# Diagonal 16x16 blocks of a triangular inverse by substitution on VectorE, the turn reordered, and a row of cumulated decays broadcast by a transfer

**Profile.** One profiled execution on the slowest core, in us unless ns is written; L12 is line 12 of the kernel. 1 busy time (PEld: TensorE's weight loads), 2 busy tenths in 40 slices (PEclk: granted clock), 3 DMA queues, 4 the chain that ended last, 5 costly groups with the idle time before them and its releaser, 6 DMA issues. The chain is left out here.

```text
span 2416.5 us, 37410 instructions
## 1 busy us (share of the span) xinstructions
PE 2153.3 (89%) x11546; PEld 1749.1 (72%) x11546; DVE 1531.0 (63%) x2561; ACT 1135.2 (47%) x1829; POOL 380.2 (16%) x364
## 2 busy tenths in 40 slices
PE   5999999999979999999999599956999999999940
PEld 4887888878858878878788388845777776676630
DVE  5574666646665746666466366775777767666647
ACT  5454444444454444444444322313666655555546
POOL 0201102011002011020010000002333322232210
PEclk9999999999989999999999799977999999999975
DMA  3101101011021011010110444425999999999959
GB/s 111 42 27 44 37 18 53 18 41 39 22 90 39 27 36 38 24 45 27 36 44 9 169 161 144 148 104 228 361 368 357 359 371 359 357 356 348 346 222 369
DMA packets 96412, 362.33 MB, mean 150 GB/s; under 512 B 18480, under 2 KB 34992, under 8 KB 71728
## 3 DMA queue, kind: packets, MB, share of 16 engines
q1 hardware_dynamic: 68656, 293.59, 33.5%
q0 software_dynamic: 20736, 41.99, 4.5%
q10 hardware_dynamic: 6912, 25.17, 2.6%
HBM read 327.12 MB, written 67.11 MB: 163 GB/s over the span
## 5 line engine op out<-in xcount | busy, mean ns | idle before, releaser
L907 PE MATMUL ps<-hT_hi,W_hi 128*128 128x512 f32 x1024 | 417.5, 408 | 15.1 <-issue 15.1
L909 PE MATMUL ps<-hT_hi,W_lo 128*128 128x512 f32 x1024 | 403.4, 394 | 3.3 <-issue 3.2
L908 PE MATMUL ps<-hT_lo,W_hi 128*128 128x512 f32 x1024 | 401.8, 392 | 0.0
L1761 DVE TENSOR_TENSOR e_w_lo<-e_wgu,e_w_hi 128x1024 fp32r<-128x1024 f32 x192 | 229.6, 1222 | 143.8 <-ACT e_w_hi L1707 137.5
L1707 ACT ACTIVATE e_w_hi<-e_wgu 128x1024 fp32r<-128x1024 f32 x192 | 197.2, 1056 | 192.2 <-DMA e_wgu<-in_w_up 122.6
L1824 PE MATMUL e_gu<-e_w_hi,e_x_hi 128*128 128x512 f32 x512 | 227.8, 445 | 9.0 <-DVE e_x_lo L1768 9.0
L907 PEld LDWEIGHTS ps<-hT_hi,W_hi 128*128 128x128 f32 x1024 | 194.6, 190 | 53.6 <-issue 20.0
L909 PEld LDWEIGHTS ps<-hT_hi,W_lo 128*128 128x128 f32 x1024 | 193.8, 189 | 47.7 <-issue 6.6
L908 PEld LDWEIGHTS ps<-hT_lo,W_hi 128*128 128x128 f32 x1024 | 194.9, 190 | 34.2
L1826 PE MATMUL e_gu<-e_w_hi,e_x_lo 128*128 128x512 f32 x512 | 202.6, 396 | 0.0
L1825 PE MATMUL e_gu<-e_w_lo,e_x_hi 128*128 128x512 f32 x512 | 201.4, 393 | 0.0
(11 more groups left out here) (366 smaller groups left out, 4330.4 us busy)
## 6 DMA issues: line engine op xcount, KB each, us to landing
e_wgu<-in_w_gate SPq DMA_DIRECT2D x48, 1024.0 KB, 9.1
e_wgu<-in_w_up SPq DMA_DIRECT2D x48, 1024.0 KB, 20.9
e_wd<-in_w_down SPq DMA_DIRECT2D x48, 1024.0 KB, 15.8
W<-in_w_proj SPq DMA_DIRECT2D x65, 512.0 KB, 3.6
k_wgu<-in_w_gate SPq DMA_DIRECT2D x16, 1024.0 KB, 8.9
k_wgu<-in_w_up SPq DMA_DIRECT2D x16, 1024.0 KB, 20.8
k_wd<-in_w_down SPq DMA_DIRECT2D x16, 1024.0 KB, 15.5
c_y<-tmp_y SPq DMA_DIRECT2D x16, 1024.0 KB, 14.9
```

The lines of the kernel that those rows point to most:

```text
L907: mm(out, l_hi, r_hi, start=(k == 0), stop=False)
L908: mm(out, l_hi, r_lo, start=False, stop=False)
L909: return mm(out, l_lo, r_hi, start=False, stop=(k == KD - 1))
L1761: V.tensor_tensor(by_gate(part_of(w_lo, q)), raw_part(i, q), by_gate(part_of(w_hi, q)).bitcast(F32), ALU.subtract).then_inc(E["wlo"], 1)
```

**Timings so far.**

| what | us |
|---|---|
| time, median of three runs | 2415.83 |
| profiled execution: its own time | 2418.17 |
| profiled execution: its span | 2416.5 |
| TensorE busy (PE) | 2153.3 (89% of the span) |
| VectorE busy (DVE) | 1531.0 (63%) |
| ScalarE busy (ACT) | 1135.2 (47%) |
| PE busy in 300 to 500 us, in the trunk | 189.91 of 200 |
| DVE busy in the same stretch | 124.11 of 200 |
| ACT busy in the same stretch | 88.94 of 200 |

**Computes.**

```python
gc = jnp.cumsum(to_chunks(g), axis=-1)
diff = gc[..., :, None] - gc[..., None, :]
dec = jnp.where(incl, jnp.exp(jnp.where(incl, diff, 0.0)), 0.0)
kk = jnp.einsum('nbhtk,nbhsk->nbhts', kc, kc)
a_mat = jnp.where(strict, bc[..., :, None] * kk * dec, 0.0)
rhs = jnp.concatenate([kc * (bc * jnp.exp(gc))[..., None], vc * bc[..., None]], axis=-1)
sol = lax.linalg.triangular_solve(a_mat, rhs, left_side=True, lower=True, unit_diagonal=True)
```

**Modification.** The first three levels of the inverse go: the 16x16 diagonal blocks of `AT_` are written to DRAM by eight transfers, read back by eight more, each block's 256 numbers to all of its 16 partitions, and inverted by VectorE in 15 steps of a product and a sum; `solve` starts at level 3. The row copy `GR` of the cumulated decay is no longer eight products with `UI`, but a transfer from a small table in DRAM. Projections are reordered: `Z` goes from third place to just before `solve(3)`, `Gk` and half of `Gv` go ahead, and `KT` and `KK` with them; `split(7)`, the preparation of the last weight block, moves from before the inverse to within it on both engines.

```diff
@@ SyncE, in each turn @@
                         load(head, b)
+                        if b == 2:
+                            t.wait_last("zg")
+                            sp.wait_ge(N.sem["grw"], half * 16 + 16)
+                            t.hold()
+                            sp.dma_start(c4(GB), a["grow"].rearrange("(c h) t -> h c t", h=HEADS)[bass.ds(head, 1)]
+                                         .rearrange("h c t -> (h c) t").partition_broadcast(P)).then_inc(S.sem["gb"], 16)
+                    t.wait("at", NG)
+                    t.hold()
+                    for b in range(P // BLK):
+                        sp.dma_start(a["diag"][b].rearrange("(c k i) -> k c i", k=BLK, i=BLK),
+                                     c4(AT_[b * BLK:(b + 1) * BLK])[:, :, b * BLK:(b + 1) * BLK])\
+                            .then_inc(S.sem["diagw"], 16)
+                    t.wait("diagw", 16 * (P // BLK))
+                    t.hold()
+                    for b in range(P // BLK):
+                        sp.dma_start(B_[b * BLK:(b + 1) * BLK], a["diag"][b].partition_broadcast(BLK))\
+                            .then_inc(S.sem["diagr"], 16)
                     t.wait("wlo", 8)
                     t.hold()
                     with sp.If(head < HEADS - 1):
@@ ScalarE @@
                     use(TANH_EXP)
                     copies(1, "rawv", raw["v"][:, HALO + GRP:HALO + HALF], bank_at[("Gv", 1)][:], need="pGV")
                     first_tap(2)
-                    for l in range(4):
-                        solve_out(l)
+                    split(7)
                     t.wait("conv", 9)
                     t.done(A(tmp["v"], conv["v"], ACT.Tanh, scale=0.5), "thc")
+                    project_out("Z", "thZ", H["lf"], ACT.Tanh, scale=0.5)
+                    solve_out(3)
+                    split(8)
                     solve_out(4)
-                    split(8)
                     solve_out(5)
@@ VectorE @@
                     split(6)
-                    conv_silu(0)
-                    for j in range(1, TAPS):
-                        conv_tap(1, j)
...
-                    conv_silu(1)
-                    split(7)
+                    t.done(V.memset(Y_[:], 0.0), "eye")
+                    t.done(V.tensor_copy(XC, cst[:, C_UNIT:C_UNIT + BLK].unsqueeze(1).to_broadcast([P, NC, BLK])), "xc")
...
+                    for j in range(1, TAPS):
+                        conv_tap(2, j)
+                    t.wait("diagr", 16 * P // BLK)
+                    bv = B_[:].rearrange("p (c n) -> p c n", c=NC)
+                    t.done(V.memset(bv[:, :, 0:BLK * BLK:BLK + 1], 1.0), "ones")
+                    t.wait("ones", 1)
+                    t.wait("xc", 1)
+                    for i in range(1, BLK):
+                        if i > 1:
+                            t.wait("sr", i - 1)
+                        t.done(V.tensor_tensor(XM[:, :, 0:i + 1], XC[:, :, 0:i + 1], bv[:, :, i:(i + 1) * BLK:BLK],
+                                               ALU.mult), "sm")
+                        t.wait("sm", i)
+                        t.done(V.tensor_reduce(XC[:, :, i], XM[:, :, 0:i + 1], AX.X, ALU.add), "sr")
+                    t.wait("sr", BLK - 1)
...
+                    for g in range(NG):
+                        t.hold()
+                        t.done(V.copy_predicated(gs(Y_, g).rearrange("p (c b i) -> p c b i", c=CPG, i=BLK), mk,
+                                                 XC[:, g * CPG:(g + 1) * CPG].unsqueeze(2)
+                                                 .to_broadcast([P, CPG, P // BLK, BLK])), "xy")
                         t.wait("xy", g + 1)
                         t.done(V.transpose(gs(X_, g), gs(Y_, g)), "yt")
...
+                    conv_silu(2)
+                    for g in range(NG):
+                        silu(g, "zh", H["zh"], H["lf"], "Z")
+                    solve_merge(3)
+                    for g in range(NG):
+                        t.wait("pQK", g + 1)
+                        t.done(V.tensor_tensor(gs(QKD, g), bank_at[("QK", g)][:], gs(DECT, g), ALU.mult), "qkd")
+                    split(7)
+                    solve_merge(4)
...
+                    solve_merge(5)
+                    split(8)
@@ TensorE @@
-                    for g in range(NG):
-                        project(5, "Gk", g, "rawk")
-                    t.wait("init", 1)
-                    for g in range(NG):
-                        out = job(("GR", g), "dm", g + 1)
-                        for c in range(CPG):
-                            last = mm(ck(out, c), ck(GB, g * CPG + c), UI, start=True, stop=True)
-                        t.done(last, "pGR")
+                    project(5, "Gv", 0, "rawv")
+                    t.wait("c2", 2)
+                    turned("KT", "kdec", conv["k"])
+                    products("KK", "at", conv["k"], conv["k"])
                     t.wait("att", 10)
...
-                    project(6, "Gv", 0, "rawv")
-
+                    project(5, "Gv", 1, "rawv")
                     for g in range(NG):
                         t.wait("sqh", g + 1)
                         t.done(mm(job(("NH", g), "lnh", g + 1)[:], ones, gs(H["kh"], g), start=True, stop=True), "pNH")
-                    t.wait("c2", 2)
-                    turned("KT", "kdec", conv["k"])
-                    project(6, "Gv", 1, "rawv")
-                    products("KK", "at", conv["k"], conv["k"])
                     products("QK", "qkd", conv["k"], conv["q"])
-                    for l in range(5):
-                        solve(l)
+                    for g in range(NG):
+                        project(6, "Z", g, "zh")
+                    solve(3)
                     t.wait("c2", 3)
                     turned("VT", "rv", conv["v"])
+                    solve(4)
                     solve(5)
```

More of the change, by code:

```diff
@@ L54 @@
 SOLVE_LEVELS = (1, 2, 4, 8, 16, 32, 64)
+BLK = 16
+WEIGHT_ORDER = (0, 1, 3, 4, 5, 6, 2, 7)
 C_ID, C_UI, C_ONE, C_SCAN = 0, 128, 256, 384
@@ L59 @@
 COL_EPS, COL_EPS4, COL_LNHQ, COL_GO, COL_HALF, COL_1P5 = range(6)
-C_TRUNK = C_COL + 6
+C_UNIT = C_COL + 6
+C_TRUNK = C_UNIT + BLK
 C_US = C_TRUNK
@@ L68 @@
 M_SOL = 0
+M_BLK = 0
 M_SOLT = M_SOL + 7 * 64
@@ L81, in constant_tables @@
     c[:, C_ONE:C_ONE + P] = 1.0
+    c[:, C_UNIT:C_UNIT + BLK] = i[:, None] % BLK == np.arange(BLK)[None, :]
     c[:, C_SCAN:C_SCAN + HALF] = (np.arange(HALF) % P != 0)[None, :]
@@ L98, in constant_tables @@
         m[:, M_SOLT + l * 64:M_SOLT + (l + 1) * 64] = i[:, None] // h == late[None, :] // h - 1
+    m[:, M_BLK:M_BLK + P] = i[:, None] // BLK == i[None, :] // BLK
     m[:, M_ATTF:M_ATTF + P] = (i[:, None] // 8 == i[None, :] // 8) & (i[:, None] <= i[None, :])
@@ L109, in psum_banks @@
         [(("P", l, 1), None)] + [(("X" if l < 5 else "Y", l, g), None) for g in range(NG)]
[L110 to L113, removed]
+    jobs = pair("F", "Q", "VF") + level(0) + level(1) + pair("Gq") + level(2) + level(3) + pair("V")
+    jobs += pair("Gk", "KL", "AF", "DS") + [(("Gv", 0), None)] + pair("KT", "KK")
+    jobs += [(("OH", g), 6 + g) for g in range(NG)] + [(("Gv", 1), None)] + pair("NH")
     jobs += [(("QK", g), 6 + g) for g in range(NG)]
-    for l in range(5):
-        jobs += solve(l)
-    jobs += pair("VT") + solve(5) + pair("WT")
+    jobs += pair("Z") + solve(3) + pair("VT") + solve(4) + solve(5) + pair("WT")
     jobs += [(("OG", g), 6 + g) for g in range(NG)] + [(("Gz", g), 4 + g) for g in range(NG)]
@@ L188, in trunk @@
         H = {n: sb("h_" + n, HALF) for n in
-             ("kh", "cum", "qh", "zh", "v", "d0", "d1", "e0", "e1", "m0", "m1", "att", "qe", "kl", "o", "lf")}
+             ("kh", "cum", "qh", "zh", "v", "d0", "d1", "e1", "m1", "att", "qe", "kl", "o", "lf")}
+        EM = sb("h_e0m0", 2, HALF)
+        H["e0"], H["m0"] = EM[:, 0, :], EM[:, 1, :]
+        B_ = EM[:].rearrange("p g n -> p (g n)")
         SH = sb("SH", NC + 1, P)
@@ L213, in trunk @@
         VN = sb("VN", 2, P)
+        GROW = VN[0:NC * HEADS, 0, :]
+        XC, XM = (VN[:, i, :].rearrange("p (c i) -> p c i", i=BLK) for i in range(2))
         HALOS = sb("HALOS", HEADS, 3, HALO)
@@ L286, in trunk @@
             conv=9, thc=3, c2=3, sqc=2, ksq=2, kss=2, kw=4, kln=1, khr=1, zg=2, dm=2, dx=2, dec=2,
-            pKK=2, at=2, xy=2, eye=2, yt=10, pP=12, P=12, pX=10, X=10, pXT=2, XT=2, pY=2, Y=2,
+            pKK=2, at=2, eye=1, xc=1, diagw=16 * P // BLK, diagr=16 * P // BLK, ones=1, sm=BLK - 1, sr=BLK - 1, xy=2, yt=4,
+            pP=6, P=6, pX=4, X=4, pXT=2, XT=2, pY=2, Y=2,
             pKT=2, rk=2, kdec=2, pVT=2, rv=2, pWT=2, nw=2, pQK=2, qkd=2, qg=2,
@@ L313, in load @@
             def load(head, b):
-                sp.dma_start(W[:], a["w_proj"][bass.ds(head, 1), :, b].rearrange("h p k c -> p (h k) c"))\
+                sp.dma_start(W[:], a["w_proj"][bass.ds(head, 1), :, WEIGHT_ORDER[b]].rearrange("h p k c -> p (h k) c"))\
                     .then_inc(S.sem["w"], 16)
@@ L320, in _ @@
             with sp.Fori(0, NHALF) as half:
```

(119 more changed lines are left out.)

13 lines of the change are left out of this document (2 added, 11 removed).

**After the run.** Run time went up by 3.4%.

The changed kernel takes 2494.36 us (median of four runs, 2491.41 to 2514.63) against 2416.07 us for the kernel before in the same comparison: a ratio of 1.034 over all runs (1.032 by the two medians), with a 95% interval of 1.0282 to 1.0398. By the medians that is some 78 us more, or about 10 us for each of the eight turns. The products that the change removes are gone, and the kernel is slower all the same.

A forecast was written before the change was run, and what follows sets the result against it. TensorE, 95% busy, was taken to bound the trunk's eight turns; two waits nearly use up the 12.9 us saved and the clock costs 1 to 3, so 0 to 3 us lost a turn, some 12 in all: 2427 us, range 2375 to 2470.

The forecast's parts named there:

- The products that go: TensorE's inverse: three levels at 3.7 us and eight row products at 0.23 us go, saving 12.9 us a turn.
- First wait, for the substitution: TensorE ahead of solve(3), reached at about 101 us of the turn: idles 5 to 6 us until VectorE has finished.
- The walk: Program order: VectorE's substitution starts after the taps of v, behind ScalarE's norm of the other head, about 97 us in.
- the small operations: VectorE's substitution: 30 dependent operations at 0.20 us and a gap, about 0.26 us each, take 7.8 us.
- Whether the transfers fit: Diagonal blocks out to DRAM and back: some 15 us available, weight blocks land in 3.6 us, so expected to fit.
- Second wait, for the weight block: ScalarE's split(8) ahead of solve_out(4): block fetched near 115 us, 3.6 us landing, 1.1 us copy; solve(4)'s copy 5 to 6 us late.
- The slow clock: TensorE products after the two added pauses a turn: lower clock, costing 1 to 3 us a turn.
- The other side: Block for split(8) arrives in time, or substitution starts earlier: 5 us a turn kept, about 2375 us; faster given 0.36.
- the merge of level 4: In the inverse: comes at about 121.5 us of the turn, before at 122 us, so the saving is nearly used up.

**Why the prediction was right in its direction and wrong in its size.**

The prediction said 2427 us, in a range of 2375 to 2470, slower rather than faster. The measured time is 2494.36 us. The direction and the places of the loss were right; the size was not, and the time lies outside the range. The step that failed most is the price of the slow clock behind the two new pauses, put at 1 to 3 us a turn and measured at 6.2; the first pause, put at 5 to 6 us and measured at 8.6, comes next.

**The main cause.** Each turn saves about 12 us of products and pays about 21.5 us for two new pauses of TensorE. The sum closes with four kernels. With both pauses taken away (VectorE's small operations left out, one copy of ScalarE moved) a turn takes 139.05 us, against 150.94 before the change: 11.9 us saved. With the pauses kept but filled by idle products, so that the clock stays at 1.00, it takes 154.31 us: 15.3 us for the two waits, as the list of waits has it (8.6 and 6.7). With the pauses as they are it takes 160.53 us: 6.2 us more for products at half the clock. 15.3 + 6.2 - 11.9 = 9.6 us a turn, 77 us over eight turns, and 78 us were measured. In the first pause TensorE waits for VectorE's substitution, the 15 dependent steps that invert the 16x16 blocks: TensorE reached level 3 at 322.90 us of the trace and VectorE was done at 331.4. The second pause comes from program order: ScalarE's copy of the next head's weight block stood ahead of its copies for level 4 of the inverse, and that block could be fetched only once VectorE had finished the weight block before it, a step that the change had moved into the inverse. With that one ScalarE call moved behind the inverse the kernel took 2400.32 us, 0.9909 of the time before the change.

**The products that go.** The prediction took 3.7 us for each of three levels and 0.23 us for each of eight more products, 12.9 us a turn. With both pauses gone 11.9 us showed, and 12.6 in the six of eight turns whose clock stayed at 1.00 through the inverse. The term was right within 0.3 us.

**First wait, for the substitution.** The prediction put it at 5 to 6 us; it was 8.6. TensorE reached level 3 of the inverse at 322.90 us of the trace, 100.3 us behind the start of its turn (222.55), where 101 was said. The walk had the right blocker, the taps of v behind ScalarE's norm of the other head: they end at 319.02, 96.5 us into the turn, where 97 was said. The mis-sized terms lie behind it: the read-back from DRAM came 1.93 us later than VectorE was ready, and the small operations took 9.0 us with a memset ahead of them (8.8 without), not 7.8. They had been sized from an operation on eight columns (0.20 us), but the products grow to 128 columns and 0.37 us. With these operations left out the wait was 0.2 us although every transfer stayed.

**Whether the transfers fit.** The prediction gave the transfers of the blocks out to DRAM and back some 15 us and expected them to fit. VectorE was ready 319.02 - 305.97 = 13.05 us behind the first issue, and they took 320.95 - 305.97 = 15.0 us, 1.9 us too long. Nearly half is issuing: 16 transfers at 0.4 to 0.5 us each, 7.2 us in all. The prediction had only the landing time of a single weight block (3.6 us) and no term for issuing. The Trainium skill, "DMA: Bandwidth & Descriptors", section "Anatomy of one DMA — SWDGE (gpsimd) path", puts about 2 us of fixed cost on a transfer, most of it the receipt of the write. It says this of transfers issued from GpSimd; here they come from SyncE, and the small writes landed 1.5 us after issue (median), somewhat below that figure, and the read-backs 5.3 us, far above it. Why the read-backs take so long is not shown.

**Second wait, for the weight block.** The prediction said 5 to 6 us and the fetch of the next head's block near 115 us of the turn. It was 6.7 us, and VectorE's step that frees the buffer ended at 341.10 - 222.55 = 118.6 us, late by about the excess of the first wait. Fetch and copy took 3.75 and 1.06 us, as said. The mechanism held: with ScalarE's copy moved, the wait was gone.

**The slow clock.** This was the largest miss, a term of the sum that was sized far too small. The prediction gave the two pauses 1 to 3 us a turn, from the start of a turn, where 2.63 us of idle time are followed by products of 0.63 us for a short while (some 3 us in the kernel before). It was 6.2 us, the difference that idle products in the pauses made (160.53 against 154.31 us). In the second turn the granted clock behind the second pause stayed at 0.50, 1.2 GHz, for over 19 us: through the rest of the inverse and into the recurrent steps. In the fifth turn it was back at 1.00 some 3 us behind a pause of the same size. The Trainium skill, "TensorE: Matmul & The Clock Gate", section "HAM oscillation — how this bites in real kernels", tells of waits for transfers that cool TensorE again and again, each time charged to the products behind them. The trace agrees, with waits for VectorE and ScalarE in that place: in the second turn the granted clock is 1.00 ahead of the first pause and 0.50 behind each of the two, and with idle products in the pauses it is 1.00 from 322 to 340 us.

**The other side.** The strongest way to a faster kernel was said to be that the block for the copy ahead of level 4 arrives in time, for 2375 us. Without that wait the kernel took 2400.32 us: faster than before indeed, but by less, mostly since the first wait is 3.1 us a turn longer than had been reckoned.

**The sum.** By the middles of its own terms the prediction had -12.9 + 5.5 + 5.5 + 2 = 0.1 us a turn, against 9.6 measured. The difference divides so: 3.1 us from the first wait, 1.2 from the second, 4.2 from the clock and 1.0 from the products' gain (0.7 of it the clock in two turns of the kernel without pauses). The prediction went another way to its 0 to 3 us a turn, by the merge of level 4, which it put at 121.5 us of the turn, against 122.2 in the kernel before, with the clock added. The merge came at 348.95 - 222.55 = 126.4 us. That turn was 11.3 us longer than before the change, so some 7 us of it were lost behind this merge, where the clock stood at 0.50.

**What to carry to other kernels.**

Where an engine bounds a stage, taking work from it pays only if nothing new makes it wait; walk the program order of every engine, as a copy that serves the next iteration can hold up one that this iteration needs (here 6.7 us of wait and, with the clock, 11.3 us a turn for one line). A pause of TensorE can cost more than itself: the work behind it ran at half the clock for 3 us in one turn and for over 19 us in another, so a range for it must allow for both. Where a pause can't be removed, idle products in it can be cheaper than none (here 52 us of 2494 were won back). A chain of small dependent operations is sized by its largest forms, and a round trip through DRAM by its issues as well as by its landing.

**What the runs showed of the hardware.**

Pauses of equal size did not have equal effects. Ahead of the same products a pause of 6.78 us in the second turn of the changed kernel was followed by over 19 us at a granted clock of 0.50, and one of 6.74 us in the fifth by some 3 us. With only the second pause gone (ScalarE's copy moved), the clock in the second turn was at 1.00 from 322 to 330 us and yet fell again, to a mean of 0.53, from 330 to 341 us. And with both pauses gone it fell in two of the eight turns, behind groups of products with no wait longer than 1.44 us. This is the fourth (window in us; its length; busy time of PE, PEld, DVE, ACT and POOL; granted clock; DMA share; GB/s):

```profile
586.00:596.00 10.00, 8.39 (x75) 8.16 (x76) 9.09 (x18) 2.59 (x5) 0.00 (x0) 1.00 0.17 48
598.00:602.00 4.00, 3.71 (x21) 3.43 (x21) 2.00 (x3) 1.68 (x3) 0.00 (x0) 0.50 0.00 0
```

In the second turn of the same kernel the same groups, with the same wait of 1.44 us, ran at 1.00. With idle products in both pauses the clock fell there in one turn of eight. So the small waits alone are followed by the lower clock in some turns. With both pauses it was still at 0.50 some 10 us behind the second one in five of the eight turns. What decides it in a given turn is not settled by these runs. With only ScalarE's copy moved the turns run from 146.7 to 153.3 us.

VectorE's small products in the substitution grew by (0.37 - 0.19) / (128 - 16) = 1.6 ns a column, its sums by (0.29 - 0.17) / 112 = 1.1 ns. The products read one operand at a stride of 64 bytes. Products of packed tiles elsewhere in the changed kernel took 0.686 us at 128x512 (line 923) and 0.224 at 128x64 (line 1463), 1.0 ns a column. The Trainium skill, "SBUF — State Buffer", section "Door 1: The DMA port swizzle", says that accesses which cross to a new 16-byte line pay a penalty. The trace agrees in direction, but no run here has the same product in the same short rows on packed data, so the stride is not shown to be the cause.
